# Startup of a decoder layer: weight loads issued in waves of three, small setup work moved later

## The edit

The `x` loads of the first two tiles of 128 positions and the three `browf` loads move to the front of the SyncE list. `wa3` is no longer issued in `setup_a`, but in a new `wave1` with `w_in` groups 0 and 3, after the first two `prenorm`. All casting loads use depth 3. The later groups are regrouped, and the products with staged constants (`pool_w`, `pb2`, `WtT`, `Dg`) move into `small_prep`, after the last `xposeE` of block 0.

```diff
@@ setup_a
         dma("sp", cin[32:33, :], cp, [], [B_abf])
+        blocks[0]["xload"](0)
+        blocks[0]["xload"](1)
+        mset("dve", browf[:, :], 0.0, [B_xn[0]])
+        dma("sp", browf[0:1, :], sgb_row, [], [B_xn[0]])
+        dma("sp", browf[32:33, :], sgb_row, [], [B_xn[0]])
+        dma("sp", browf[64:65, :], sgb_row, [], [B_xn[0]])
         dma("sp", ng[:, :], ng_l, [], [bf("ng")])
         for j in range(4):
             dma("sp", ba[j][:, :], b_ada[0:1, j * 512:(j + 1) * 512].partition_broadcast(PW), [], [B_ba[j]])
-        for j in range(NWA):
-            cdma(wa[j][:, :, :], w_ada_v[:, :, j * 512:(j + 1) * 512], B_wa[j])
+        for j in range(3):
+            cdma(wa[j][:, :, :], w_ada_v[:, :, j * 512:(j + 1) * 512], B_wa[j], depth=3)
...
-        mset("dve", browf[:, :], 0.0, [B_xn[0]])
-        dma("sp", browf[0:1, :], sgb_row, [], [B_xn[0]])
-        dma("sp", browf[32:33, :], sgb_row, [], [B_xn[0]])
-        dma("sp", browf[64:65, :], sgb_row, [], [B_xn[0]])
         dma("pool", band_bf[:, :, :], k_band.rearrange("p (i t) -> p i t", t=128), [], [bf("band")])
-        (the products pool_w_bf, pb2, WtT, Dg)
...
+    def small_prep():
+        (the products pool_w_bf, pb2, WtT, Dg)
+    def wave1():
+        cdma(wa[3][:, :, :], w_ada_v[:, :, 3 * 512:4 * 512], B_wa[3], depth=3)
+        wdma(0, depth=3)
+        wdma(3, depth=3)
     def build_wq2():
-        for g in (0, 3, 2, 1, 4):
-            wdma(g, depth=4)
-        cdma(wag[0][:, :, :], w_ada_v[:, :, 4 * 512:5 * 512], [bf("w_out_g0")], depth=4)
-        def rest():
-            cdma(wag[1][:, :, :], w_ada_v[:, :, 5 * 512:6 * 512], [bf("w_out_g1")])
-            for g in (5, 7):
-                wdma(g)
-            cdma(w_ba_bf[:, :, :], w_ba.rearrange("(k p) n -> p k n", p=128), [bf("w_ba")])
-            cdma(w_bb_bf[:, :, :], w_bb.rearrange("(k p) n -> p k n", p=128), [bf("w_bb")])
-            for g in (6, 8):
-                wdma(g)
+        for g in (2, 1, 4):
+            wdma(g, depth=3)
+        cdma(wag[0][:, :, :], w_ada_v[:, :, 4 * 512:5 * 512], [bf("w_out_g0")], depth=3)
+        cdma(wag[1][:, :, :], w_ada_v[:, :, 5 * 512:6 * 512], [bf("w_out_g1")], depth=3)
+        wdma(5, depth=3)
+        def w3():
+            wdma(7, depth=3)
+            cdma(w_ba_bf[:, :, :], w_ba.rearrange("(k p) n -> p k n", p=128), [bf("w_ba")], depth=3)
+            cdma(w_bb_bf[:, :, :], w_bb.rearrange("(k p) n -> p k n", p=128), [bf("w_bb")], depth=3)
+        def w4():
+            wdma(6, depth=3)
+            wdma(8, depth=3)
...
-        wq.append(rest)
+        wq.append(w3)
+        wq.append(w4)
@@ w_out_dma: depth=3 added
@@ _body
                 if i in (1, 3):
-                    wq_pop(2)
+                    wq_pop(1)
@@ order of calls
-    b0["xload"](0)
-    b0["xload"](1)
     setup_b()
     b0["prenorm"](0)
     b0["prenorm"](1)
+    wave1()
...
     b0["xposeE"](3)
+    small_prep()
```

More of the change, by code:

```diff
@@ L552, in setup_a @@
              [B_xn[0], B_xn[1]], [bf("brow")])
+    def small_prep():
+        tten("dve", pool_w_bf[:, :, :].rearrange("p g d -> p (g d)"), stg_pw[:, :], stg_psc[:, :], ALU.mult,
+             B_spw + B_spsc, [bf("pool_w")])
+        tten("dve", pb2[:, :], pb_t[:, :], psc_t[:, :], ALU.mult, [bf("pb_t"), bf("psc_t")], [bf("pb2")])
+        for g in range(4):
+            tten("dve", WtT[:, g, :], stg_sw[:, g * 128:(g + 1) * 128], stg_tril[:, :], ALU.mult,
+                 [bf("jk"), B_aprev], [bf("WtT")])
+            ts("dve", Dg[:, g, :], ident_f[0:NS, 0:NS], w00_bc[:, g:g + 1], None, ALU.mult, None,
+               [bf("ident_f"), bf("w00")], [bf("Dg")])
@@ L570, in build_wq2 @@
         wq.append(lambda: [dma("sp", ba[j - 2][:, :], b_ada[0:1, j * 512:(j + 1) * 512].partition_broadcast(PW), [],
                                [B_ba[j - 2]]) for j in (4, 5)])
-        wq.append(rest)
+        wq.append(w3)
+        wq.append(w4)
     def w_out_dma():
-        cdma(w_out_bf[:, :, :], w_out.rearrange("(k p) n -> p k n", p=128), [bf("w_out"), bf("w_out_g0"), bf("w_out_g1")])
+        cdma(w_out_bf[:, :, :], w_out.rearrange("(k p) n -> p k n", p=128), [bf("w_out"), bf("w_out_g0"), bf("w_out_g1")],
+             depth=3)
```

## The computation

```python
def layer(x, c, prefix, pos0, ...):
    mod = jax.nn.silu(c) @ w_ada + b_ada
    shift, scale, gate = jnp.split(mod, 3, axis=-1)
    h = rmsnorm(x, norm_gain) * (1.0 + scale[:, None]) + shift[:, None]
    z = h @ w_in                                    # (T,1024) @ (1024,4608)
    a, ga, u, v, gb, ma, mb = jnp.split(z, [...], axis=-1)
    ya, new_pool = pool_mixer(a, prefix, pos0, pool_w, pool_b, pool_scale)
    ya = ya * jax.nn.silu(ga)
    yb, new_v = spatial_gate(u, v, sgu_ln_g, sgu_ln_b, sgu_w, sgu_b)
    yb = yb * jax.nn.silu(gb)
    merged = jax.nn.sigmoid(ma) * (ya @ w_branch_a) + jax.nn.sigmoid(mb) * (yb @ w_branch_b)
    return x + gate[:, None] * (merged @ w_out), new_pool, new_v
# y = rmsnorm(layer output); prompt (8, 2048, 1024), sample (128, 1, 1024), one layer
```

## Where the time went without the edit

| | |
|---|---|
| median of 2 runs | 589.94 us (587.27 to 592.61) |
| profiled execution, time | 585.66 us |
| its span on the slowest core (core 2) | 583.2 us (578.8 to 583.2 over the cores) |
| TensorE matmul busy | 452.7 us, 78% of the span |
| VectorE, ScalarE, GpSimd busy | 252.2, 156.4, 127.5 us |
| chain that ended last | PE 62%, DMA 14%, DVE 7%, issue 7%, POOL 6% |
| casting DMAs (software queue) | 20.35 MB, 24.3% of 16 engines' span |

### Its profile

The page is one execution under the profiler, slowest core; times in us unless marked ns, Lnnn a source line. Parts: engine busy times, 40 slices in busy tenths (PEclk is TensorE's granted clock), DMA queues, the critical chain, the costliest instruction groups (busy, mean ns, idle before and its releaser), DMA issues.

```text
span 583.2 us, 7923 instructions; the slowest of 8 cores (578.8 to 583.2 us)
## 1 busy us (share of the span) xinstructions
PE 452.7 (78%) x2496; PEld 215.4 (37%) x2496; DVE 252.2 (43%) x485; ACT 156.4 (27%) x275; POOL 127.5 (22%) x192
## 2 busy tenths in 40 slices
PE   0000626969779989689998996999899778899793
PEld 0000312424234444344444443444444344444541
DVE  0003351254312297644227955422696652222367
ACT  1000323233212224414223252522224233222212
POOL 4000310522212121404212130422212301222211
PEclk9999967879879999979999997999999987899888
DMA  8972299999995023412002160010205001100202
GB/s 110 186 166 90 72 188 192 153 165 149 193 176 95 0 74 126 130 38 69 6 0 74 72 217 1 9 64 1 73 37 167 34 3 38 43 1 0 73 38 114
DMA packets 27870, 50.09 MB, mean 86 GB/s; under 512 B 2301, under 2 KB 18037, under 8 KB 27813
## 3 DMA queue, kind: packets, MB, share of 16 engines
q0 software_dynamic: 17984, 20.35, 24.3%
q1 hardware_dynamic: 9845, 29.24, 15.7%
HBM read 61.12 MB, written 9.27 MB: 121 GB/s over the span
## 4 chain that ended last, share of the span: by engine, by line
PE 62%; DMA 14%; DVE 7%; issue 7%; POOL 6%; ACT 2%; another core or an unknown queue 1%; DVEq 0%; POOLq 0%; SPq 0%; ACTq 0%
PE pbk L439 61%; DMA w_in_bf<-w_in 5%; DMA psc_t<-psc_l 4%; DMA ba<-b_ada 3%; POOL vtmp L450 2%; DMA browf<-sgb_row 2%; DVE st L744 2%; POOL rstd L454 2%; PE ptr L442 1%; DVE hT L450 1%; POOL w_in_bf L436 1%; ACT a_bf L445 1%; DVE mv L745 1%; DVE pooledT L449 1%
## 5 line engine op out<-in xcount | busy, mean ns | idle before, releaser
L439 PE MATMUL pbk<-hT,w_in_bf 128*128 128x512 bf16 x896 | 217.6, 396 | 3.5 <-DVE a_s L460 3.2
L439 PEld LDWEIGHTS pbk<-hT,w_in_bf 128*128 128x128 bf16 x896 | 89.1, 101 | 111.3 <-issue 20.8
L454 DVE TENSOR_TENSOR t<-pbk,sma 128x512 bf16<-128x512 f32 (+1 forms) x40 | 23.5, 588 | 119.7 <-PE pbk L439 119.5
L439 PE MATMUL pbk<-w_in_bf,hT 128*128 128x512 bf16 x272 | 64.6, 402 | 4.5 <-DMA w_in_bf<-w_in 4.5
L454 POOL TENSOR_TENSOR mergedT<-t,t 128x512 bf16<-128x512 bf16 x32 | 36.9, 1152 | 140.2 <-DVE t L454 135.4
L439 PE MATMUL pbk<-w_out_bf,mergedT 128*128 128x512 bf16 x256 | 58.1, 385 | 5.1 <-DVE hT L450 4.8
L442 PE MATMUL ptr<-ident_b,xn 128*128 128x128 bf16 (+1 forms) x136 | 11.2, 236 | 57.8 <-DVE xn L449 47.8
L445 ACT ACTIVATE sma<-pbk 128x512 bf16<-128x512 f32 (+1 forms) x40 | 20.6, 515 | 94.7 <-PE pbk L439 94.7
L439 PEld LDWEIGHTS pbk<-w_in_bf,hT 128*128 128x128 bf16 x272 | 27.8, 103 | 40.7 <-issue 12.0
L439 PE MATMUL pbk<-ug,w_bb_bf 128*128 128x512 bf16 x128 | 33.7, 387 | 6.0 <-DMA w_bb_bf<-w_bb 6.0
L439 PEld LDWEIGHTS pbk<-w_out_bf,mergedT 128*128 128x128 bf16 x256 | 24.8, 99 | 34.4 <-issue 7.2
(11 more groups left out here) (113 smaller groups left out, 447.1 us busy)
## 6 DMA issues: line engine op xcount, KB each, us to landing
w_in_bf<-w_in POOLq DMA_DIRECT2D x9, 1024.0 KB, 34.5
xb<-xp SPq DMA_DIRECT2D x16, 512.0 KB, 8.2
xr<-xp SPq DMA_DIRECT2D x16, 512.0 KB, 4.9
yp<-xr SPq DMA_DIRECT2D x16, 512.0 KB, 2.8
wa<-w_ada POOLq DMA_DIRECT2D x4, 1024.0 KB, 33.2
wag<-w_ada POOLq DMA_DIRECT2D x2, 1024.0 KB, 24.7
w_out_bf<-w_out POOLq DMA_DIRECT2D x1, 2048.0 KB, 37.4
w_ba_bf<-w_ba POOLq DMA_DIRECT2D x1, 1024.0 KB, 42.0
```

The lines of the kernel that those rows point to most:

```text
L439: return S.add("pe", lambda e, o=out, l=lhsT, rh=rhs, s0=start, s1=stop: e.matmul(o, l, rh, start=s0, stop=s1), r, w)
L454: return S.add(eng, lambda e, o=out, a=in0, b=in1, p=op: e.tensor_tensor(o, a, b, p), r, w)
```

## Forecast, written ahead of the run

The prediction took block 0 to be bound by the weight loads: the merge starts near 147 us in place of 157.4 us, a gain of 10 to 11 us, with TensorE the bound behind it. It forecast 579 us, range 566 to 593.

## On the chip

New time over old: 0.9843, so faster.

The changed kernel takes 578.71 us (median of 11 runs, 576.96 to 581.66); the kernel before, beside it, 587.61 us (10 runs). The ratio is 0.9843, 95% interval 0.9811 to 0.9876: 1.6% faster, and the medians are 8.9 us apart. Some executions of a kernel are slower, with the cores of a die at a lower granted clock; they are left out of the ratios, not of the medians. The profiled execution took 577.56 us; its slowest core, core 6, has a span of 575.1 us (566.3 to 575.1 over the cores).

What follows compares the result with a forecast made beforehand.

Steps and rivals of the forecast that it cites:

- What the stall cost: Block 0's merge: TensorE's wait for w_bb counted as 5.97 us, so without it the merge before starts at 157.4 us.
- When the casting queue is filled again: Startup: two browf loads at 15 to 20 us and a short one; brow ends near 37 us, wave1 starts near 42.
- The rate of the loads: Casting loads from wave1 to w_bb: 12 transfers at 8.3 us, 100 us, so w_bb lands near 142 us.
- The 3 us of empty queue that were allowed: Casting queue: w_in group 2 waits for the norms of x tiles 2 and 3; 3 us allowed.
- the merge starts near 147 us: Block 0: GpSimd waits for w_ba near 137 us, then some 10 us of gating and gate work precede the merge.
- The forecast gain of 10 to 11 us: Block 0's merge starts near 147 us in place of 157.4 us; behind it TensorE is the bound, unchanged.
- The way to the other side: x tiles 2 and 3 arrive 15 us after wave1 has drained; depth-3 waits push the merge past 158 us: 592 us.

## Afterwards

### Why the prediction was right, and where its sum was not

**The main cause.** In the kernel before, TensorE stood still for 5.97 us in block 0's merge until the weight `w_bb` landed, at 163.5 us. In the changed kernel `w_bb` lands at 143.6 us, 17 us before TensorE uses it, and that wait, worth 8.4 us, is gone. It lands earlier because the casting loads of `w_in` start at 34.3 us in place of 70.4 us on the slowest core: the `brow` arithmetic, which holds up the first norms and with them GpSimd's issues, ends at 29.3 us in place of 58.7 us. With any one of the three pieces that make this early start undone, most or all of the gain is gone: 592.46 us with the staged products back ahead of the brow arithmetic, 593.12 us with x and browf at the end of SyncE's list, 588.3 us with the first wave of loads after all four norms, against 578.71 us with all three and 589.66 us for the kernel before. These three kernels lose it in another place than the kernel before: `w_bb` is in time in them too, landing 16 to 18 us before its use, but the last V norm of block 0 (`vtmp` and `rstd` of its tile 3, which GpSimd computes between the issues) comes at 133.6 to 142.6 us, in place of 122.5 us before the change and 125.6 us after it. So the gain is the stall taken out, less what this norm comes later. The depth of 3 on the last five loads is no part of the gain: without it there the kernel took 571.98 us. For the loads ahead of them no run shows what the depth does.

**What the stall cost.** The prediction counted it as its idle time, 5.97 us. It costs 8.4 us (81.8 against 73.4 us from the V norm of tile 3 to the eighth and last product of the merge), because TensorE comes out of it at a lower granted clock. One row of the windows view, kernel before, from the end of the stall, and one of the kernel after, in its second merge step (window, length, busy us of PE, PEld, DVE, ACT, POOL with their instructions, granted clock, DMA share, GB/s):

```profile
163.50:170.20 6.70, 6.67 (x20) 2.54 (x21) 0.69 (x1) 0.60 (x1) 1.15 (x1) 0.63 1.16 167
```

```profile
161.45:166.60 5.15, 5.15 (x25) 2.35 (x24) 1.35 (x3) 1.19 (x2) 1.15 (x1) 1.00 1.09 288
```

After 5.97 us of waiting, the granted clock is 0.63 over the window, between the levels of 1.2 and 2.4 GHz; where nothing was waited for, it is 1.00, the upper one. The four w_bb matmuls took 1.86 us in place of 1.03, and the 16 behind them 5.21 us in place of 3.62 (TensorE's timeline, kernel before):

```profile
165.19 5.21 PE L439 MATMUL pbk<-hT,w_in_bf 128*128 128x512 bf16 x16
```

That is 2.4 us, and 5.97 + 2.4 = 8.4 us. The first step of the merge, ahead of the stall, is slow in both kernels (5.23 and 5.19 us) and so makes no difference.

**When the casting queue is filled again: too late by 9 us.** The prediction let the brow arithmetic end near 37 us and the first wave start near 42 us, with two of the three browf loads at the time of a round under load, 15 to 20 us. By its own lower bound that sum is short: from 6 us on, two loads of 15 us and a short one end near 37 us, and the arithmetic takes 4 us more. The loads took 9.93, 4.50 and 4.49 us; brow ended at 29.3 us, and the wave was issued at 32.88 us.

**The rate of the loads: too fast, by as much.** 12 transfers at 8.3 us, 100 us, were to bring w_bb at 142 us. It landed at 143.6 us (issued at 124.74 us, 18.9 us to landing), so 12 transfers took 110.8 us, 9.2 us each. The 8.3 us came from a stretch in which the small loads were through; now they and x run beside the first wave, whose three transfers need until 70.7 us, 37.8 us. The nine behind them took 72.9 us, 8.1 us each. In the three kernels named above, whose wave starts at 55 to 61 us, when most of the small loads are through, the 12 transfers took 8.1 to 8.4 us each: the rate was right for a queue that has the DMA engines nearly to itself. Over the first 220 us the median x load takes 26.8 us in place of 6.0. The Trainium skill, "DMA: Bandwidth & Descriptors", section "Issuing engines are not separate DMA queues", says that DMAs run on the same 16 engines and interleave, whichever engine starts them. The slower x loads agree with it. The 3 us of empty queue that were allowed are there: between 66 and 72 us the DMA share is 0.45, with 1.16 and 1.18 on either side, which is, as an estimate from these shares, 3.7 us of empty queue.

**The step that failed: "the merge starts near 147 us".** It started at 154.70 us. The prediction saw that GpSimd would stand in the depth-3 waits and timed one of them well (w_ba landing near 137 us; the issue behind it came at 137.90 us), but that wait holds nobody: the first product with `sgb` behind it waited for ScalarE until 141.96 us. The one that counts comes earlier. GpSimd waits for w_in group 5 before it issues w_bb at 124.74 us, the V norm of tile 3 follows at 125.55 us, and VectorE and TensorE stand behind it, TensorE for 9.60 us. That norm came at 122.51 us before the change: the weights are 20 us earlier, the engine that issues them computes 3 us later (0.8 us on the median core). With the waits taken off the last five loads it came at 117.02 us, and the merge at 146.27 us.

**Why the number was still right.** In part by luck. The forecast gain of 10 to 11 us was the distance from a merge start near 147 us to 157.4 us, where the merge before would have started without its stall. By the traces it runs from 154.70 to 159.9 us (151.47 + 8.4): a merge start that was 7.7 us too good and a stall that was 2.4 us too cheap err in opposite directions, and 5.3 us are left at the end of the merge on the two slowest cores (204.28 against 198.95 us). Behind the merge these two cores differ by 2.8 us more (378.9 against 376.2 us to the end), for a reason that stays open, which makes the 8.1 us between the two profiled spans; the medians of the runs are 8.9 us apart. And the forecast took its gain off 589.94 us, a median of two runs, where the kernel before took 587.61 us beside the changed one: a gain about 2 us too large, from a base 2.3 us too high, gave 579 us. On the median core the same account reads 8.4 us won at the stall, 0.8 us lost at the norm, 7.7 us left at the end of the merge.

**The way to the other side** did not happen. The prediction had named one way to 592 us: tiles 2 and 3 of x coming 15 us after the first wave has drained. The norm of tile 2 was at 64.59 us, and the wave drained at 70.7 us.

### What to carry to other kernels

Where one engine both issues loads and computes, a limit on loads in flight is a wait in that engine's own program: before setting it, look what computation stands behind each issue and who waits for that. Here the limit on the last five loads held up a norm by 8.5 us (125.55 against 117.02 us). A DMA queue that runs nearly empty in the startup is worth tracing back to the first computation that held the issuing engine; here it was a bias row that shared memory with the first norm's output. And the time of a stall is more than its idle time where the instructions behind it run slower. The Trainium skill, "DMA: Bandwidth & Descriptors", section "SWDGE vs HWDGE vs iDMA", says that a DMA that casts can only be issued by GpSimd, so these loads cannot simply move to an idle queue. The traces agree as far as they go, as all casting loads here are in the software queue that GpSimd issues, and no run moved one.

### What was not expected of the hardware

A stall of 5.97 us in front of the merge cost TensorE 2.4 us more in the instructions behind it, at a granted clock of 0.63. And the eight cores, with the same program, are far apart in one execution, in an order that changes: in the 12 executions of the changed kernel their spans differ by 7.5 to 15.7 us (median 10.9), and seven different cores were the slowest in one or another of them. In the 21 executions of the kernel before that the ratios go by, they differ by 5.6 to 17.0 us (median 9.1). The profiled execution of the kernel before, with 4.4 us, is closer together than any of these, so that two slowest cores of single profiles, 5.3 us apart at the end of the merge, are a poorer measure of the gain than the median cores, 7.7 us apart. No run here shows what sets the order of the cores.
